# Splitting the memory tokens on GpSimd, attending memory by head, and four passes over the last mem_v chunks

**Trace summary.** One profiled execution on the slowest core, in us unless ns is written; L12 is line 12 of the kernel. 1 busy time (PEld: TensorE's weight loads), 2 busy tenths in 40 slices (PEclk: granted clock), 3 DMA queues, 4 the chain that ended last, 5 costly groups with the idle time before them and its releaser, 6 DMA issues.

```text
span 500.2 us, 6180 instructions; the slowest of 8 cores (497.4 to 500.2 us)
## 1 busy us (share of the span) xinstructions
PE 484.2 (97%) x2357; PEld 397.8 (80%) x2357; DVE 363.8 (73%) x425; ACT 279.1 (56%) x356; POOL 20.4 (4%) x12
## 2 busy tenths in 40 slices
PE   7999999999999999999999989999998899999994
PEld 5888888888888888888888778898887678888883
DVE  3769674378555545928868889899557899889896
ACT  4554122368453354725666575658447577669672
POOL 0000000000000000210112500000000000000000
PEclk9999999999999999999999999999999999999999
DMA  7999401279567297810110999999998999999701
GB/s 215 317 330 288 128 0 43 85 223 289 186 207 223 64 301 237 284 48 2 42 43 2 316 333 263 322 334 304 321 339 268 293 339 333 322 327 337 250 1 42
DMA packets 30413, 107.57 MB, mean 215 GB/s; under 512 B 3504, under 2 KB 3888, under 8 KB 30384
## 3 DMA queue, kind: packets, MB, share of 16 engines
q1 hardware_dynamic: 30384, 107.18, 66.7%
HBM read 106.64 MB, written 0.52 MB: 214 GB/s over the span
## 4 chain that ended last, share of the span: by engine, by line
PE 91%; DVE 6%; issue 1%; DMA 1%; ACT 1%; SPq 0%; ACTq 0%; DVEq 0%
PE ps L469 88%; PE ps L512 3%; DVE lo_first L1114 2%; DMA raw_first<-windowT 1%; DVE stats L1362 1%; DVE memT_lo L1114 0%; DVE x L1375 0%; DVE mq L1375 0%; DVE x L1370 0%; DVE mq L1370 0%; DVE mq L1359 0%; DVE x L1359 0%; DVE mix_sb L1341 0%; DVE mix L1333 0%; ACT memT_hi L898 0%
## 5 line engine op out<-in xcount | busy, mean ns | idle before, releaser
L1114 DVE TENSOR_TENSOR lo_first<-raw_first,w_hi 128x1024 fp32r<-128x1024 f32 (+1 forms) x103 | 122.7, 1232 | 27.4 <-ACT w_hi L898 27.2
L898 ACT ACTIVATE w_hi<-raw_first 128x1024 fp32r<-128x1024 f32 (+1 forms) x111 | 110.8, 1046 | 21.6 <-PE ps L469 15.3
L469 PE MATMUL ps<-w_hi,x_hi 128*128 128x512 f32 x208 | 71.6, 402 | 1.7 <-ACT x_hi L898 1.7
L469 PE MATMUL ps<-w_hi,x_lo 128*128 128x512 f32 x208 | 71.2, 401 | 0.0
L469 PE MATMUL ps<-lo_first,x_hi 128*128 128x512 f32 x174 | 59.6, 402 | 0.0
L469 PEld LDWEIGHTS ps<-w_hi,x_hi 128*128 128x128 f32 x208 | 40.0, 193 | 11.8 <-ACT x_hi L898 2.4
L469 PEld LDWEIGHTS ps<-w_hi,x_lo 128*128 128x128 f32 x208 | 39.7, 191 | 9.6
L469 PE MATMUL ps<-w_hi,tb_hi 128*128 128x512 f32 x120 | 45.7, 403 | 1.1 <-DVE lo_first L1114 1.1
L469 PE MATMUL ps<-w_hi,tb_lo 128*128 128x512 f32 x120 | 44.8, 395 | 0.0
L469 PEld LDWEIGHTS ps<-lo_first,x_hi 128*128 128x128 f32 x174 | 33.3, 192 | 7.8
L1102 POOL TENSOR_TENSOR lo_first<-raw_first,w_hi 128x1024 fp32r<-128x1024 f32 x8 | 20.2, 2534 | 266.0 <-ACT w_hi L898 266.0
(11 more groups left out here) (243 smaller groups left out, 999.2 us busy)
## 6 DMA issues: line engine op xcount, KB each, us to landing
raw_first<-stream SPq DMA_DIRECT2D x101, 512.0 KB, 8.2
raw_mem<-stream SPq DMA_DIRECT2D x24, 512.0 KB, 16.5
raw_gates<-stream SPq DMA_DIRECT2D x19, 512.0 KB, 14.7
raw_heads<-stream SPq DMA_DIRECT2D x16, 512.0 KB, 19.1
raw_window<-stream SPq DMA_DIRECT2D x15, 512.0 KB, 16.8
raw_first<-tokens SPq DMA_DIRECT2D x8, 512.0 KB, 6.0
raw_first<-windowT SPq DMA_DIRECT2D x5, 512.0 KB, 13.0
ln_gain<-rows SPq DMA_DIRECT2D x3, 512.0 KB, 17.5
```

The lines of the kernel that those rows point to most:

```text
L469: return pe.matmul(out, l, r, start=start, stop=stop, skip_group_check=True)
L898: act.activation(parts(i)[0], raw_as_parts(i), ACT.Copy).then_inc(hi_done, 1)
L1114: dve.tensor_tensor(lo, raw_as_parts(i), f32(hi), ALU.subtract).then_inc(lo_done, 1)
```

**Starting point.**

- time, median of 3 runs: 502.46 us (lowest 502.28)
- the profiled execution's own time: 501.95 us
- its span, slowest core: 500.2 us (others 497.4 to 499.7)
- busy: TensorE matmul (PE): 484.2 us (97%)
- VectorE (DVE): 363.8 us (73%)
- ScalarE (ACT): 279.1 us (56%)
- GpSimd (POOL): 20.4 us (4%)
- chain that ended last: PE 91%, DVE 6%, issue 1%, DMA 1%, ACT 1%
- granted TensorE clock, mean: 0.992 to 0.998 of full speed
- DMA: 107.57 MB, 215 GB/s over the span

**Computes.**

```
y_sb  = stick_breaking_attention(sb_q, sb_k, sb_v) @ w_sb_o
y_ret = (silu(r_g) * head_norm(retention(r_q, r_k, r_v))) @ w_ret_o
x     = LN(alpha * x + (gate0 * y_sb + gate1 * y_ret) @ w_mix_o)

q    = (x @ w_mem_q).reshape(B, S, 4, 256)
k, v = split(mem @ w_mem_kv)                 # 256 memory tokens, 4 heads x 256
p    = softmax(q k^T * 256 ** -0.5)
x    = LN(alpha * x + (p v).reshape(B, S, 1024) @ w_mem_o)
x    = LN(alpha * x + swiglu_ffn(x))
```

**Patch.** The two chunks of memory tokens (memt) move in the stream from behind ret_o 7 to between ret_o 5 and ret_o 6; ScalarE rounds them together with ret_o 6 and 7, ahead of the last pair's turned weights, and GpSimd, which now has every chunk from ret_o 0 to ret_o 7 in the stream's order, makes their low halves in place of VectorE. HALVED goes from 3 to 4, and the last four mem_v chunks are walked in four passes (two column halves x two tiles of memory tokens). Attending, scaling, turning and projecting go by single heads. ScalarE and VectorE take mem_o chunks at other places.

```diff
@@ -74,7 +74,8 @@
 for k in range(KT):
     ITEMS += ([("tokens", k + 1)] if k + 1 < KT else []) + gate_items(k) + [("ret_v", k)]
 ITEMS += [("sb_k", p) for p in range(SB_PAIRS)]
-ITEMS += [("ret_o", k) for k in range(KT)] + [("memt", 0), ("memt", 1)] + [("mem_k", k) for k in range(2)]
+ITEMS += [("ret_o", k) for k in range(6)] + [("memt", 0), ("memt", 1)] + [("ret_o", k) for k in range(6, KT)]
+ITEMS += [("mem_k", k) for k in range(2)]
 ITEMS += [("sb_o", k) for k in range(SB_WIDTH // P)] + [("mem_k", k) for k in range(2, 4)]
 ITEMS += [("mix_o", k) for k in range(KT)] + [("mem_k", k) for k in range(4, KT)]
 ITEMS += [(name, k) for name in ("mem_q", "mem_v", "mem_o") for k in range(KT)]
@@ -107,7 +108,7 @@
         RING_AT[AT[item]] = len(RING_AT)
 RING_ITEMS = list(RING_AT)
 SHARED = [i for i, item in enumerate(ITEMS) if item[0] not in PER_CORE and item[0] != "ret_k1" and item != ("first_keys", 1)]
-POOL_LO = [AT["ret_o", k] for k in range(KT)]
+POOL_LO = list(range(AT["ret_o", 0], AT["ret_o", KT - 1] + 1))
 SHARED_AT = {i: n for n, i in enumerate(SHARED)}
 
 
@@ -162,14 +163,15 @@
     TURNS += [("w", 4 * p + n) for n in range(4)]
     if p == SB_PAIRS - 2:
         TURNS += [("ret", 0), ("ret", 1)]
-for name in ("mix", "x1", "mem_q", "prob", "mem_out", "x2"):
+for name in ("mix", "x1", "mem_q", "prob"):
     TURNS += [(name, 0), (name, 1)]
+TURNS += [("mem_out", h) for h in range(MEM_HEADS)] + [("x2", 0), ("x2", 1)]
 TURNS += [("hidden", j) for j in range(FFN_GROUPS)]
 TURN_AT = {turn: n + 1 for n, turn in enumerate(TURNS)}
 
 ROW_LN, ROW_GATE = 0, 6
 
-HALVED = 3
+HALVED = 4
 
 
 
@@ -385,13 +387,15 @@
             if name == "hidden":
                 w = group_tiles(n)
                 return tuple(t[:, n % 2, 0:w, :] for t in (hT_hi, hT_lo))
-            both = (ta_hi, ta_lo) if name in ("mix", "mem_q", "mem_out") else (tb_hi, tb_lo)
+            if name == "mem_out":
+                return tuple(t[:, 2 * n:2 * n + 2, :] for t in (ta_hi, ta_lo))
+            both = (ta_hi, ta_lo) if name in ("mix", "mem_q") else (tb_hi, tb_lo)
             return tuple(t[:, 4 * n:4 * n + 4, :] for t in both)
 
         def turn_bank(name, n):
             b = {"ret_q": 6, "ret_k": 7, "sb_q": 4, "w": 4 + n % 4, "ret": 3 - n, "mix": 2 + n, "x1": 2 + n,
-                 "hidden": 4 + n % 2}.get(name, 6 + n)
-            return ps[:, b, 0:P * (group_tiles(n) if name == "hidden" else 4)]
+                 "hidden": 4 + n % 2, "mem_out": 6 + n % 2}.get(name, 6 + n)
+            return ps[:, b, 0:P * (group_tiles(n) if name == "hidden" else 2 if name == "mem_out" else 4)]
 
         def turn_source(name, n):
 
@@ -424,7 +428,7 @@
                         if RAW_FREED[i][0] == "sb_o":
                             sp.wait_ge(mix_ready, 2)
                         if RAW_FREED[i] == ("mem_v", KT - 1):
-                            sp.wait_ge(mo_ready, 2)
+                            sp.wait_ge(mo_ready, MEM_HEADS)
                     sp.dma_start(raw(i), source(i)).then_inc(raw_loaded[RAW_SLOT[i]], 16)
                 loaded[0] = max(loaded[0], end)
 
@@ -758,20 +762,19 @@
             mem_keys(range(7, KT))
             project_turned("mem_q", "x1", 0, tb_hi, tb_lo)
 
-            def mem_value_half(k, h):
+            def mem_value_part(k, h, m):
                 hi, lo = chunk_hi("mem_v", k), chunk_lo("mem_v", k)
-                for m in range(2):
-                    if k == 0 and h:
-
-                        pe.wait_ge(mk_lo_done, m + 1)
-                    x = triple(ps[:, 2 + 2 * h + m, :], memT_hi[:, k, tile(m)], memT_lo[:, k, tile(m)],
-                               hi[:, half(h)], lo[:, half(h)], k == 0, k == KT - 1)
-                return x
+                if k == 0 and h:
+
+                    pe.wait_ge(mk_lo_done, m + 1)
+                return triple(ps[:, 2 + 2 * h + m, :], memT_hi[:, k, tile(m)], memT_lo[:, k, tile(m)],
+                              hi[:, half(h)], lo[:, half(h)], k == 0, k == KT - 1)
 
             def mem_values(ks):
                 for k in ks:
-                    mem_value_half(k, 0)
-                    mem_value_half(k, 1).then_inc(ring_used, 1)
+                    for n in range(4):
+                        x = mem_value_part(k, n // 2, n % 2)
+                    x.then_inc(ring_used, 1)
 
             mem_values(range(0, 2))
             pe.wait_ge(mk_lo_done, 4)
@@ -784,42 +787,59 @@
                                mk_hi[:, 2 * h + c, :], mk_lo[:, 2 * h + c, :], c == 0 and h % 2 == 0, c == 1)
                 if h % 2:
                     x.then_inc(ms_ready, 1)
-            def attend(n):
-
-                pe.wait_ge(mv_lo_done, 2 * n + 2)
-                wait_turn("prob", n)
-                for h in (2 * n, 2 * n + 1):
-                    for m in range(2):
-                        x = triple(ps[:, n, h % 2 * MEM:(h % 2 + 1) * MEM], tb_hi[:, 2 * h + m, :], tb_lo[:, 2 * h + m, :],
-                                   mv_hi[:, m, h * MEM_DIM:(h + 1) * MEM_DIM], mv_lo[:, m, h * MEM_DIM:(h + 1) * MEM_DIM],
-                                   m == 0 and h % 2 == 0, m == 1)
+            def attend(h):
+
+                pe.wait_ge(mv_lo_done, 2 * (h // 2) + 2)
+                wait_turn("prob", h // 2)
+                if h >= 2:
+                    pe.wait_ge(mo_scaled, h - 1)
+                for m in range(2):
+                    x = triple(ps[:, h % 2, 0:MEM_DIM], tb_hi[:, 2 * h + m, :], tb_lo[:, 2 * h + m, :],
+                               mv_hi[:, m, h * MEM_DIM:(h + 1) * MEM_DIM], mv_lo[:, m, h * MEM_DIM:(h + 1) * MEM_DIM],
+                               m == 0, m == 1)
                 x.then_inc(mo_ready, 1)
 
-            def turn_attended(n):
-                pe.wait_ge(mo_scaled, n + 1)
-                turn("mem_out", n, mo[:, half(n)])
-
+            def turn_attended(h):
+                pe.wait_ge(mo_scaled, h + 1)
+                if h >= 2:
+                    wait_turn("mem_out", h - 2)
+                turn("mem_out", h, mo[:, h * MEM_DIM:(h + 1) * MEM_DIM], 2)
+
+            def project_attended(h):
+                wait_turn("mem_out", h)
+                project("mem_o", range(2 * h, 2 * h + 2), 2, ta_hi, ta_lo)
+
+            halved = range(KT - HALVED, KT)
             mem_values(range(4, KT - HALVED))
-            for n in range(2):
-                pe.wait_ge(exp_done, 2 * n + 2)
-                turn("prob", n, prob[:, half(n)])
-
-            for k in range(KT - HALVED, KT):
-                x = mem_value_half(k, 0)
-            x.then_inc(mv_ready, 1)
-            for k in range(KT - HALVED, KT):
-                if k == KT - 1:
-                    attend(0)
-                mem_value_half(k, 1).then_inc(ring_used, 1)
+            for m in range(2):
+                for k in halved:
+                    x = mem_value_part(k, 0, m)
+                    if m == 0 and k == KT - HALVED + 1:
+                        for n in range(2):
+                            pe.wait_ge(exp_done, 2 * n + 2)
+                            turn("prob", n, prob[:, half(n)])
+                x.then_inc(mv_ready, 1)
+            for k in halved:
+                mem_value_part(k, 1, 0)
+            attend(0)
+            for k in halved[:2]:
+                mem_value_part(k, 1, 1).then_inc(ring_used, 1)
+            attend(1)
             turn_attended(0)
-            wait_turn("mem_out", 0)
-            project("mem_o", range(0, 2), 2, ta_hi, ta_lo)
-            attend(1)
+            for k in halved[2:]:
+                mem_value_part(k, 1, 1).then_inc(ring_used, 1)
+            turn_attended(1)
+            project_attended(0)
+            attend(2)
+            attend(3)
+            wait_turn("mem_out", 1)
             project("mem_o", range(2, 3), 2, ta_hi, ta_lo)
-            turn_attended(1)
+            turn_attended(2)
             project("mem_o", range(3, 4), 2, ta_hi, ta_lo)
-            wait_turn("mem_out", 1)
-            project("mem_o", range(4, KT), 2, ta_hi, ta_lo, first_bank_first=2)
+            turn_attended(3)
+            project_attended(2)
+            wait_turn("mem_out", 3)
+            project("mem_o", range(6, KT), 2, ta_hi, ta_lo, first_bank_first=2)
 
             keep_warm(WARM_NORM, 0, ta_hi[:, 0, :], ta_hi[:, 0:4, :])
             for n in range(2):
@@ -1013,7 +1033,7 @@
                                            scale=rstd[:, h:h + 1])
                     x.then_inc(ret_normed, 1)
                 if p == SB_PAIRS - 1:
-                    hi_to(AT["memt", 0])
+                    hi_to(AT["mem_k", 0])
                     weights_high(p)
                     hi_to(AT["sb_o", 0])
                 else:
@@ -1051,28 +1071,29 @@
             hi_to(lead("mem_v", 1))
             turn_high("mem_q", 0)
             turn_high("mem_q", 1)
-            hi_to(lead("mem_v", 3))
+            hi_to(lead("mem_v", KT - HALVED - 1, HALVED + 1))
             for h in range(MEM_HEADS):
                 act.wait_ge(max_ready, h // 2 + 1)
```

(48 more changed lines are left out.)

**Predicted.** TensorE was taken to bound the kernel (busy 484.2 of 500.2 us). About 0.7 us lost at the memory tokens and 1.0 us won in the cross-attention made 0.3 us won: 502.2 us, range 500.3 to 504.0 us.

**After the run.** The kernel now needs 0.57% less time.

The changed kernel took 499.32 us against 502.55 us, median of six runs each; the ratio of the two is 0.9943, interval 0.9931 to 0.9955. By that ratio 2.9 us are won (2.3 to 3.5), or 0.6%; the two medians lie 3.2 us apart. Two of the six runs before (514.07 and 540.31 us) were in a slower state, and the ratio is of the fast runs alone.

A forecast was written before the change was run, and what follows sets the result against it.

The forecast's parts named there:

- the wait of 2.0 us ahead of mem_k 0: TensorE's wait for the low half of mem_k 0, behind the memory tokens' low halves; forecast to go, 2.0 us.
- TensorE would stand 2.7 us for it: New wait at ret_o 6: GpSimd ends it at 289.0, TensorE wants it at 286.28; 2.7 us.
- this place lost 0.7 us: Sum around the moved memory tokens: a new wait of 2.7 us in place of 2.0 us later.
- VectorE's 2.4 us of relief: At the memory tokens, now split by GpSimd: VectorE's 2.4 us are saved, but off the path.
- 1.5 us of waiting: Cross-attention wait for the turned attended values; should nearly vanish with single heads, two chunks' matmuls (1.4 us) covering the way.
- 0.5 us be given back: Cross-attention losses: about 0.2 us at the turned probabilities and some 0.3 us at mem_o 5 to 7.
- at the turned probabilities: Cross-attention: probabilities are turned after half a chunk's work less; about 0.2 us given back.
- mem_o 4 to 7: End of cross-attention: VectorE was forecast late with mem_o 5 to 7; some 0.3 us given back.
- the later loads: Four loads waiting for mem_v 4 go out 9 us later; queue dry perhaps 5 us, no price expected.

**Why the prediction was wrong.**

The main cause of the gain is a wait that went. The memory tokens' rounding and splitting now fall into time in which ScalarE (2.3 us) and GpSimd (5.0 us) stood idle around the last pair's logits, and the wait of 2.0 us ahead of mem_k 0 is gone with nothing put in its place: from the third pair's values to mem_k 0 every core took 20.8 us before and 18.6 to 18.7 us after. Moving the tokens alone made the kernel 2.6 us faster (0.9948 of before); the attended values by head alone made it 1.0 us faster (0.9980); both together gave 2.9 us (0.9943).

- The forecast said that GpSimd would reach ret_o 6 only after the two chunks of memory tokens, and that TensorE would stand 2.7 us for it, so that this place lost 0.7 us. This is the step that failed, and it failed on where ScalarE would round the tokens. The bound of a line that the diff does not touch, `hi_to(AT["ret_o", 6])` at the end of pair 2, means "every chunk ahead of ret_o 6 in the list". With memt moved ahead of ret_o 6 in the list, that line rounds the tokens as well, at 273.33 us and not at 280.8, beside ret_o 6 and 7, where the forecast and the description of the change had them. GpSimd was done with them at 281.0 and with ret_o 6 about two microseconds before it was wanted.
- The arithmetic of that step was sound for the place that it assumed, but for one term. With the tokens rounded behind the sigmoids by one changed line, TensorE stood 2.62 us for ret_o 6, against 2.7 us forecast. The kernel then took 502.39 us, 0.15% above the kernel before. The term left out was the clock: after those 2.6 us the granted clock was at 0.50 for about 3 us on six of the eight cores, which cost them about 1.4 us more (22.9 to 23.2 us from the third pair's values to mem_k 0, against 21.6 us on the two cores whose clock stayed at 1.00). The wait of 2.0 us that the change took away had such a price too, on the four of the eight cores whose clock fell behind it: 0.6 us by the end of mem_o (118.9 us from the third pair's values, against 118.3 us on the other four).
- The forecast said that VectorE's 2.4 us of relief lay off the path. The run with the tokens split early, but by VectorE, is 1.6 us slower than the changed kernel, so the choice of engine is worth that much in this place. The larger part of the reason is not the 2.4 us as such: VectorE's first subtraction was held behind GpSimd's for ret_o 5 (2.98 us in place of 1.21), and the scans began 2.5 us later. Of these 1.8 us are the hold; the rest, about 0.7 us, is by this subtraction VectorE's own work in that place. No run separates what each of the two cost.
- In the cross-attention the forecast was that 1.5 us of waiting would go and 0.5 us be given back, 1.0 us in all. The wait went. With this part alone 1.0 us were won (0.4 to 1.6), and one core's trace of the whole change shows 0.6 us for it. Both sides of that sum were sized too low: the stops had cost about 1.9 us from start to start (1.7 at the turned values, 0.2 at mem_o 4), and about 1.4 us were given back, which leaves the 0.6 us to within 0.1. Of these 0.2 us are at the turned probabilities (eight transposes from 360.55 to 361.57, before from 364.84 to 365.63), as forecast, and 1.2 us in mem_o 4 to 7, whose low halves VectorE makes last; 0.3 us had been forecast there.
- That the later loads would cost nothing was right. They went out at 370.28 us, 8 us later against TensorE's work where 9 us had been forecast, the queue was idle for about 4 us where 5 had been forecast, and the FFN never waited for a chunk's load.

The total (0.3 us won by the forecast, 2.9 us measured) was wrong by the first point: 0.7 us lost had been put where 2.2 us were won.

**What to carry to other kernels.**

Where a program states its order by bounds in a list ("split everything ahead of this item"), a move in the list also moves work at lines that the diff doesn't show; go through every bound that the moved item crosses, before any duration is added up. When a wait is to be filled by an engine that has time, look for the idle stretch by the clock, not by the busy share: here the same two chunks cost 3.6 us more when they were rounded 7 us later, and 1.6 us more when the other engine split them in the same place. And a wait of TensorE may cost more than its length, and not the same on every core: before a wait is priced from the slowest core's trace, look at the granted clock behind it on all cores.

**What the runs showed of the hardware that was not expected.**

- A subtraction on VectorE whose two sources are both in SBUF is held while GpSimd runs one of its own. In the kernel before, the 128x128 subtraction for sbT_lo took 1.69 us, and ended at 286.80, just after GpSimd's low halves of ret_o 6 and 7 (281.89 to 286.64); its other three took 0.28 or 0.29 us.

```profile
285.11 1.69 DVE L1289 TENSOR_TENSOR sbT_lo<-sb_out,sbT_hi 128x128 fp32r<-128x128 f32 x1
```

  With the tokens split by VectorE the same hold was 1.8 us long (2.98 against 1.21). VectorE's operations with a source in PSUM ran at their usual length beside GpSimd's in the changed kernel (the scan took 2.29 us from 277.61, and as long in the kernel before from 278.19, with GpSimd idle). The Trainium skill has this as a rule on the page "SBUF — State Buffer", section "SBUF: two separate sides": the port pair that VectorE and GpSimd share is an exclusive lock, over which a VectorE operation with two SBUF inputs contends with a GpSimd operation that reads SBUF; the one that starts first has it for its whole instruction, and the other blocks. The traces agree: both held subtractions ended only after GpSimd's running operation had.
- The same wait of TensorE lowered the granted clock on some cores and not on others. In the kernel before, all eight cores stood 2.0 us ahead of mem_k 0. On cores 1, 2, 3 and 5 the granted clock stayed at 1.00; on cores 0, 4, 6 and 7 it fell to 0.50, the lower of its two levels (1.2 GHz), and did so 0.2 to 1.4 us after the wait had ended, with TensorE busy again. With the tokens rounded late all eight stood 2.6 us; the clock stayed at 1.00 on cores 1 and 6, and fell to 0.50 on the other six, between 0.5 us before the end of the wait and 0.8 us behind it. What decides between the cores is open. The windows of the kernel before, first those of core 5, the wait and what came after it, then the same for core 0, whose wait ended at 291.13 (the clock is the last column but two):

```profile
291.50:293.50 2.00, 0.07 (x1) 0.00 (x0) 2.00 (x3) 1.76 (x4) 0.00 (x0) 1.00 1.06 307
293.50:295.50 2.00, 1.94 (x16) 1.97 (x17) 1.90 (x5) 0.00 (x0) 0.00 (x0) 1.00 1.01 311
...
290.00:292.00 2.00, 0.87 (x7) 0.90 (x8) 2.00 (x2) 0.83 (x3) 0.00 (x0) 1.00 0.99 356
292.00:294.00 2.00, 2.00 (x12) 2.00 (x11) 1.48 (x6) 0.68 (x2) 0.00 (x0) 0.55 1.03 297
```
